# Feed-forward projections as seven products of quarter blocks

## What was changed

From round 2 on, a projection piece is seen as a 2 x 2 grid of quarter blocks: A11 to A22 of the weights (first digit: gate or up, second: half of the 1024 features), B11 to B22 of h (first digit: half of the features, second: half of the tokens). Seven products of sums of these blocks give the four quarters of the result, each product over 4 x 128 features with 256 tokens. GpSimd forms the four weight sums of each piece (S1 to S4) in the buffer val, ScalarE and VectorE split A22, the sums and A11, A12 apart, and VectorE forms four sums over h (T1 to T4) once a stage, in the rows of the norm's gain and offset, which are loaded later. After each product VectorE or ScalarE combines the PSUM banks in SBUF; Silu and product then run on halves. The storage of the hidden values moves into a part of the constants, which GpSimd writes again after the first stage.

```diff
@@ -120,19 +120,44 @@
 AT = {p: n for n, p in enumerate(PIECES)}
 
 
+SEVEN = 2
+def seven(n):
+    stage, what, i = PIECES[n]
+    return stage[:3] == "ffn" and what in "ab" and i >= SEVEN
+BLOCK = {"a": {"A22": 0, "S": 1, "A1": 5}, "b": {"A1": 4, "A22": 7, "S": 8}}
 def _slots():
 
 
     where, before, last = [], [], {}
     for n, (stage, what, i) in enumerate(PIECES):
         if stage[:3] == "ffn" and what == "o" and i < ROUNDS - 1:
-            s = SLOTS
-            before.append(last[s] if i else AT[stage, "a", 0])
+            s, blocks = SLOTS, ["rows"]
+            before.append(last["rows"] if i else AT[stage, "a", 0])
+        elif seven(n):
+            s, blocks = None, list(range(0, 7) if what == "a" else range(7, 12))
+            before.append(max(last.get(b, -1) for b in blocks if i == SEVEN or b not in (4, 5)))
+            blocks += [] if what == "a" else [4, 5]
         else:
-            s = min(range(SLOTS), key=lambda s: last.get(s, -1))
-            before.append(last.get(s))
+            s = min(range(SLOTS), key=lambda s: max(last.get(4 * s + b, -1) for b in range(4)))
+            blocks = range(4 * s, 4 * s + 4)
+            m = max(last.get(b, -1) for b in blocks)
+            before.append(None if m < 0 else m)
         where.append(s)
-        last[s] = n
+        for b in blocks:
+            last[b] = n
     return where, before
 
 
...
+H_BLOCK = {"B11": (0, 0), "B12": (0, 1), "B21": (1, 0), "B22": (1, 1)}
+T_BLOCK = {"T2": 0, "T4": 1, "T3": 2}
+S_BLOCK = {"S3": 0, "S1": 1, "S4": 2, "S2": 3}
+PRODUCTS = (("A11", "B11", 0), ("S2", "T2", 1), ("S1", "T1", 2), ("S3", "T3", 3),
+            ("A12", "B21", 1), ("S4", "B22", 2), ("A22", "T4", 3))
...
+def h_block(k, stage, x):
+    if x in T_BLOCK:
+        return k.t_hi[stage][:, T_BLOCK[x], :, :], k.t_lo[stage][:, T_BLOCK[x], :, :]
+    half, c = H_BLOCK["B12" if x == "T1" else x]
+    return k.h_hi[:, 4 * half:4 * half + 4, HALF[c]], k.h_lo[:, 4 * half:4 * half + 4, HALF[c]]
...
+def w_block(k, n, x):
+    if x == "A22":
+        return w_blocks(k, n, "A22", 1)
+    unit, at, count = ("S", S_BLOCK[x], 4) if x[0] == "S" else ("A1", int(x[2]) - 1, 2)
+    return tuple(w[:, at * T:(at + 1) * T] for w in w_blocks(k, n, unit, count))
...
+def tensor_seven(k, stage, r, s):
+    pe, n, prior = k.nc.tensor, AT[stage, "ab"[s], r], before_seven(stage, r, s)
+    pe.wait_ge(*k.at("w_lo", n))
+    for x, (a, b, bank) in enumerate(PRODUCTS):
+        if x < 4:
+            event = ("f_p1", "f_c11", "f_c12", "f_c21")[x]
+            pe.wait_ge(*(k.at(event, prior) if prior else k.at("f_h", (stage, r - 1, 1))))
+        else:
+            pe.wait_ge(*k.at(("f_u", "f_e", "f_g")[x - 4], (stage, r, s)))
+        if x == 1 and not prior:
+            pe.wait_ge(*k.at("t_lo", (stage, "T3")))
+        if x == 2 and not prior:
+            pe.wait_ge(*k.at("t_lo", (stage, "T1")))
+        (wh, wl), (xh, xl) = w_block(k, n, a), h_block(k, stage, b)
+        for kk in range(4):
+            w = slice(kk * P, (kk + 1) * P)
+            ins = three(k, k.bank[bank][:, 0:256], wh[:, w], wl[:, w], xh[:, kk, :], xl[:, kk, :],
+                        kk == 0, kk == 3)
+        if x < 6:
+            ins.then_inc(*k.up("f_p", (stage, r, s, x)))
+    ins.then_inc(*k.up("used", n))
...
     for r in range(1, ROUNDS):
         for s, what in enumerate("ab"):
             n = AT[stage, what, r]
+            if r >= SEVEN:
+                tensor_seven(k, stage, r, s)
+                continue
...
+def scalar_t(k, stage, x):
+    sc = k.nc.scalar
+    sc.wait_ge(*k.at("t_sum", (stage, x)))
+    if x == "T1":
+        sc.wait_ge(*k.at("used", AT[stage, "b", SEVEN - 1]))
+        sc.wait_ge(*k.at("t_sum", (stage, "T3")))
+    value, hi, lo = t_place(k, stage, x)
+    sc.activation(hi, value, ACT.Copy).then_inc(*k.up("t_hi", (stage, x)))
...
+def vector_t_rest(k, stage, x):
+    ve = k.nc.vector
+    ve.wait_ge(*k.at("t_hi", (stage, x)))
+    value, hi, lo = t_place(k, stage, x)
+    ve.tensor_tensor(lo, value, hi.bitcast(F32), SUB).then_inc(*k.up("t_lo", (stage, x)))
...
+def vector_t_sum(k, stage, x):
+    ve = k.nc.vector
+    out = t_sum(k, x).rearrange("p a (b n) -> p (a b) n", n=256)
+    plus, minus = {"T1": ("B11", "B12"), "T2": (None, "B22"), "T4": (None, "B21"), "T3": ("B22", "B12")}[x]
+    mh, ml = (y.bitcast(F32) for y in h_block(k, stage, minus))
+    if plus:
+        ph, pl = (y.bitcast(F32) for y in h_block(k, stage, plus))
+        ve.tensor_tensor(out, ph, mh, SUB).then_inc(*k.dve.up())
+        ve.wait_ge(*k.dve.at())
+        ve.tensor_tensor(out, out, pl, ADD).then_inc(*k.dve.up())
+    else:
+        source = t_sum(k, "T1" if x == "T2" else "T2").rearrange("p a (b n) -> p (a b) n", n=256)
+        ve.scalar_tensor_tensor(out, source, -1.0, mh, MULT, SUB).then_inc(*k.dve.up())
+    ve.wait_ge(*k.dve.at())
+    ve.tensor_tensor(out, out, ml, SUB).then_inc(*k.up("t_sum", (stage, x)))
...
+def gpsimd_sums(k, stage, r, s):
+    po, n, prior = k.nc.gpsimd, AT[stage, "ab"[s], r], before_seven(stage, r, s)
+    po.wait_ge(*k.at(f"loaded{buffer(n)}", n))
+    po.wait_ge(*(k.at("w_s", AT[stage, "ab"[prior[2]], prior[1]]) if prior else k.at("h_lo", (stage, 1, 3))))
+    a11, a12, a21, a22 = (raw_block(k, n, half, c) for c in range(2) for half in range(2))
+    po.tensor_tensor(sum_block(k, "S1"), a21, a22, ADD).then_inc(*k.pool.up())
+    po.wait_ge(*k.pool.at())
+    po.tensor_tensor(sum_block(k, "S2"), sum_block(k, "S1"), a11, ADD).then_inc(*k.pool.up())
+    po.tensor_tensor(sum_block(k, "S3"), a11, a21, ADD).then_inc(*k.pool.up())
+    po.wait_ge(*k.pool.at())
+    po.tensor_tensor(sum_block(k, "S4"), sum_block(k, "S2"), a12, ADD).then_inc(*k.up("sums", n))
...
+def scalar_unit_a22(k, n):
+    sc = k.nc.scalar
+    sc.wait_ge(*k.at(f"loaded{buffer(n)}", n))
+    sc.wait_ge(*k.at("used", BEFORE[n]))
+    sc.activation(wide_view(w_blocks(k, n, "A22", 1)[0]), raw_block(k, n, 1, 1), ACT.Copy
+                  ).then_inc(*k.up("u_hi", (n, "A22")))
...
+def scalar_unit_s(k, n):
+    sc, (stage, what, r) = k.nc.scalar, PIECES[n]
+    sc.wait_ge(*k.at("sums", n))
+    if what == "a" and r > SEVEN:
+        sc.wait_ge(*k.at("f_p", (stage, r - 1, 1, 1)))
+    sc.activation(w_blocks(k, n, "S", 4)[0], k.sums, ACT.Copy).then_inc(*k.up("u_hi", (n, "S")))
...
+def scalar_unit_a1(k, n):
+    sc, (stage, what, r) = k.nc.scalar, PIECES[n]
+    if what == "b":
+        sc.wait_ge(*k.at("f_p", (stage, r, 0, 1)))
+    elif r > SEVEN:
+        sc.wait_ge(*k.at("f_p", (stage, r - 1, 1, 4)))
+    sc.activation(wide_view(w_blocks(k, n, "A1", 2)[0]), a1_raw(k, n), ACT.Copy).then_inc(*k.up("u_hi", (n, "A1")))
...
+def vector_unit_s(k, n, half):
+    ve, x = k.nc.vector, slice(half * 2 * T, (half + 1) * 2 * T)
+    ve.wait_ge(*k.at("u_hi", (n, "S")))
+    hi, lo = (w[:, x] for w in w_blocks(k, n, "S", 4))
+    ins = ve.tensor_tensor(lo, k.sums[:, x], hi.bitcast(F32), SUB)
+    if half:
+        ins.then_inc(*k.up("w_s", n))
...
+def vector_mid(k, stage, r, s, x):
+    ve, key = k.nc.vector, (stage, r, s)
+    u, c22, e, p1 = k.f_c[stage][:, 0, :], k.f_c[stage][:, 1, :], k.f_h[:, s, HALF[1]], k.f_h[:, s, HALF[0]]
+    ve.wait_ge(*k.at("f_p", key + (x + 1,)))
+    if x == 0:
+        ve.wait_ge(*k.at("f_p1", key))
+        ve.tensor_tensor(u, p1, k.bank[1][:, 0:256], ADD).then_inc(*k.up("f_u", key))
+    elif x == 1:
+        ve.wait_ge(*k.at("f_u", key))
+        ve.tensor_tensor(e, u, k.bank[2][:, 0:256], ADD).then_inc(*k.up("f_e", key))
+    else:
+        ve.wait_ge(*k.at("f_e", key))
+        ve.tensor_tensor(c22, e, k.bank[3][:, 0:256], ADD)
+        ve.tensor_tensor(u, u, k.bank[3][:, 0:256], ADD).then_inc(*k.up("f_g", key))
...
+def vector_c11(k, stage, r, s):
+    ve, key, p1 = k.nc.vector, (stage, r, s), k.f_h[:, s, HALF[0]]
+    ve.wait_ge(*k.at("f_p", key + (4,)))
+    ve.tensor_tensor(p1, p1, k.bank[1][:, 0:256], ADD).then_inc(*k.up("f_c11", key))
...
+def vector_products(k, stage, r, s):
+    ve, key, c = k.nc.vector, (stage, r, s), k.f_c[stage]
+    ve.wait_ge(*k.at("used", AT[stage, "ab"[s], r]))
+    ve.wait_ge(*k.at("f_g", key))
+    ve.tensor_tensor(c[:, 0, :], c[:, 0, :], k.bank[3][:, 0:256], ADD).then_inc(*k.up("f_c21", key))
+    ve.wait_ge(*k.at("f_c21", key))
+    for t, event in enumerate(("f_x1", "f_x2")):
+        ve.wait_ge(*k.at(event, key))
+        x = k.f_h[:, s, HALF[t]]
+        ins = ve.scalar_tensor_tensor(x, x, -0.5, c[:, t, :], MULT, MULT)
+    ins.then_inc(*k.up("f_h", key))
...
+def scalar_first(k, stage, r, s):
+    sc = k.nc.scalar
+    sc.wait_ge(*k.at("oh_lo", (stage, r - 1, s)))
+    sc.wait_ge(*k.at("f_p", (stage, r, s, 0)))
+    sc.activation(k.f_h[:, s, HALF[0]], k.bank[0][:, 0:256], ACT.Copy).then_inc(*k.up("f_p1", (stage, r, s)))
...
+def scalar_products(k, stage, r, s):
+    sc, key = k.nc.scalar, (stage, r, s)
+    for t in range(2):
+        sc.wait_ge(*k.at(("f_c11", "f_c12")[t], key))
+        x = k.f_h[:, s, HALF[t]]
```

(273 more changed lines are left out.)

## What the kernel has to compute

```python
def swiglu(x, w_in, w_out):                 # w_in 1024 x 5632, w_out 2816 x 1024
    gate, up = jnp.split(x @ w_in, 2, axis=-1)
    return (jax.nn.silu(gate) * up) @ w_out
...
    for i in range(DEPTH):                  # DEPTH = 2
        h = layer_norm(DN_ALPHA * h + 0.5 * swiglu(h, ffn_w_in[i, 0], ffn_w_out[i, 0]), ln_g[i, 0], ln_b[i, 0])
        ...                                 # a mixer (gla, then retention) and its norm
        h = layer_norm(DN_ALPHA * h + 0.5 * swiglu(h, ffn_w_in[i, 1], ffn_w_out[i, 1]), ln_g[i, 2], ln_b[i, 2])
```

## Baseline

| | before |
|---|---|
| median of three runs | 2796.12 us |
| the profiled execution, its span | 2795.88 us, 2794.4 us |
| TensorE busy, mean granted clock | 2713.3 us (97%), 0.993 |
| VectorE busy | 1479.5 us (53%) |
| ScalarE busy | 900.3 us (32%) |
| GpSimd busy | 77.1 us (3%) |
| share of the chain that ended last | PE 86%, DVE 9%, ACT 2% |

### Its profile

How to read it: one execution, slowest core, us unless ns; L and a number is a source line. 1 busy time by engine, 2 the same in 40 slices (tenths; PEclk the granted TensorE clock), 3 DMA queues, 4 the chain that set the end, 5 groups by cost and what they waited for, 6 DMA issues and landing times.

```text
span 2794.4 us, 32889 instructions
## 1 busy us (share of the span) xinstructions
PE 2713.3 (97%) x14083; PEld 2265.6 (81%) x14083; DVE 1479.5 (53%) x1783; ACT 900.3 (32%) x1214; POOL 77.1 (3%) x75
## 2 busy tenths in 40 slices
PE   5999999999999999999999999999999999999998
PEld 5777877678888887878888888888889789888886
DVE  5888644455444465455444464444643643754445
ACT  3444455553222225443222232222232232322221
POOL 1112000010000000000000000000000000000000
PEclk9999999999999999999999999999999999999999
DMA  7443211223333222223333333333222222233320
GB/s 264 137 151 122 76 61 61 75 62 105 106 91 91 91 81 77 85 61 116 110 94 103 91 106 91 91 91 112 95 83 99 76 73 94 77 105 107 105 91 30
DMA packets 298019, 267.95 MB, mean 96 GB/s; under 512 B 10567, under 2 KB 272977, under 8 KB 296593
## 3 DMA queue, kind: packets, MB, share of 16 engines
q1 hardware_dynamic: 294640, 256.98, 29.7%
q0 software_dynamic: 2368, 6.64, 0.7%
q10 hardware_dynamic: 864, 2.23, 0.2%
HBM read 263.72 MB, written 2.10 MB: 95 GB/s over the span
## 4 chain that ended last, share of the span: by engine, by line
PE 86%; DVE 9%; ACT 2%; issue 1%; DMA 1%; SPq 0%; ACTq 0%; DVEq 0%
PE psum L321 16%; PE psum L323 16%; PE psum L322 16%; PE psum L388 7%; PE psum L390 7%; PE psum L389 7%; PE psum L365 3%; PE psum L367 3%; PE psum L366 3%; DVE w_lo L306 1%; DVE acc L484 1%; PE psum L2755 1%; PE psum L2309 1%; DVE stat L633 1%; DVE acc L643 1%
## 5 line engine op out<-in xcount | busy, mean ns | idle before, releaser
L321 PE MATMUL psum<-h_hi,w_hi 128*128 128x512 f32 (+1 forms) x2288 | 860.6, 376 | 13.0 <-DVE h_lo L596 5.1
L323 PE MATMUL psum<-h_hi,w_lo 128*128 128x512 f32 (+1 forms) x2288 | 843.3, 369 | 0.0
L322 PE MATMUL psum<-h_lo,w_hi 128*128 128x512 f32 (+1 forms) x2288 | 842.6, 368 | 0.0
L306 DVE TENSOR_TENSOR w_lo<-w_raw,w_hi 128x2048 fp32r<-128x2048 f32 x174 | 399.2, 2296 | 239.7 <-ACT w_hi L301 230.1
L321 PEld LDWEIGHTS psum<-h_hi,w_hi 128*128 128x128 f32 x2288 | 434.4, 190 | 88.3 <-issue 17.7
L322 PEld LDWEIGHTS psum<-h_lo,w_hi 128*128 128x128 f32 x2288 | 434.6, 190 | 72.4 <-issue 5.1
L323 PEld LDWEIGHTS psum<-h_hi,w_lo 128*128 128x128 f32 x2288 | 433.8, 190 | 72.2
L484 DVE SCALAR_TENSOR_TENSOR acc<-psum,acc 128x512 f32<-128x512 f32 x416 | 280.6, 688 | 189.7 <-PE psum L390 189.6
L301 ACT ACTIVATE w_hi<-w_raw 128x2048 fp32r<-128x2048 f32 x176 | 335.0, 1908 | 103.6 <-PE psum L390 42.1
L852 DVE SCALAR_TENSOR_TENSOR f_hffn<-f_sffn,psum 128x512 f32<-128x512 f32 x88 | 60.5, 687 | 507.3 <-ACT f_sffn L820 507.3
L820 ACT ACTIVATE f_sffn<-psum 128x512 f32<-128x512 f32 x88 | 52.6, 598 | 688.2 <-PE psum L323 688.2
(11 more groups left out here) (382 smaller groups left out, 3425.3 us busy)
## 6 DMA issues: line engine op xcount, KB each, us to landing
w_raw<-in_ffn_w_in SPq DMA_DIRECT2D x176, 512.0 KB, 5.1
w_raw<-in_ffn_w_out SPq DMA_DIRECT2D x88, 512.0 KB, 4.4
w_raw<-in_ret_w_in SPq DMA_DIRECT2D x48, 512.0 KB, 4.6
ada_raw<-in_ada_w SPq DMA_DIRECT2D x32, 512.0 KB, 4.6
w_raw<-in_odd_w_in SPq DMA_DIRECT2D x32, 512.0 KB, 5.1
w_raw<-in_even_w_in SPq DMA_DIRECT2D x24, 512.0 KB, 7.2
w_raw<-in_gla_w_in SPq DMA_DIRECT2D x24, 512.0 KB, 4.7
ada_first<-in_ada_w SPq DMA_DIRECT2D x8, 1024.0 KB, 9.3
```

The lines of the kernel that those rows point to most:

```text
L306: k.nc.vector.tensor_tensor(k.lo(n), k.w_raw[:, buffer(n), :], k.hi(n).bitcast(F32), SUB).then_inc(*k.up("w_lo", n))
L321: k.nc.tensor.matmul(out, ws, xs, start=first, stop=False)
L322: k.nc.tensor.matmul(out, ws, xl, start=False, stop=False)
L323: return k.nc.tensor.matmul(out, wl, xs, start=False, stop=last)
```

## Forecast, written ahead of the run

TensorE was taken to bound the feed-forward stages: 58 us saved by shorter pieces, minus 16 at stage entries, 4 for later weight splits and 4 in steady rounds, gives 34 us less. Predicted 2762 us, range 2741 to 2788 us.

## Timing with the edit

The edit hardly moved the run time (-0.4%).

After the change the kernel takes 2784.03 us (2782.03 to 2785.65, six runs) against 2795.62 us before: a ratio of 0.996, 95% interval 0.9948 to 0.9973, 11.6 us faster. The prediction was 2762 us with 2741 us as its lower and 2788 us as its upper bound: the time lies inside the range and the direction was right, but the gain is a third of the forecast 34 us.

The account below looks back on a forecast made before the run.

Parts of the forecast that it names:

- TensorE sets the time and each of 72 projection pieces gets 0.8 us shorter: Feed-forward stages, rounds 2 to 10: pieces fall from 10.9 to 10.1 us, all on the path, 58 us less.
- steady rounds stay at TensorE's pace with VectorE fuller: Steady rounds: VectorE busy about 25.5 us of 31, leaving one to three microseconds of slack at each wait between products.
- the 10 us of the forecast: Each steady round: GpSimd's eight additions of 1.3 us each, 10 us in all.
- The deduction of 4 us for lost tenths in steady rounds: Steady rounds: a few tenths lost per round, 4 us taken off the gain.
- The strongest way to the other side: Rounds: VectorE, slowed by GpSimd or strict order, bounds at over 33 us, 2810 us total; slower by over 0.2%: 0.09.
- the entry costs some 4 us a stage, 16 us in all, by VectorE's sums over h: Stage entry: about 17 us of VectorE sums and splits delay round 2's weights about 1 us, second product's sum 2.
- the next stage's entry pays 4 us for later weight splits: Entry of the next stage: later weight splits cost perhaps 1 us each, 4 us in all.

## Review

### Why the prediction was right in direction and wrong in size

**The main cause.** The change saves 57 us by shorter rounds and loses about 45 us, nearly all at the entries of the four stages, to GpSimd's weight sums for round 2, the first round that works with seven products. With all weight sums cut to one column the kernel took 2742.5 us, with only those of round 2 cut likewise 2742.5 us, with the whole change 2784.0 us. The sums of round 2 cost 41.5 us.

**That TensorE sets the time and each of 72 projection pieces gets 0.8 us shorter: right.** Three 256-column matmuls take 0.36 us against 0.68 us for three of 512 columns, so 84 of them take 10.1 us and 48 of the wide ones 10.9 us. A round fell from 32.64 to 31.06 us, forecast were 31.

**That steady rounds stay at TensorE's pace with VectorE fuller: right.** With the weight sums of round 3 and later at full size and those of round 2 cut, the kernel took 2742.5 us, as long as with none. GpSimd's eight additions took 13.8 us a round (498 us in 36 rounds), not the 10 us of the forecast, at no cost there. The deduction of 4 us for lost tenths in steady rounds was not needed. The strongest way to the other side, VectorE as the bound of each round at over 33 us, did not come.

**That the entry costs some 4 us a stage, 16 us in all, by VectorE's sums over h: this step failed.** The entries cost over 40 us, not 16, and the mechanism was wrong too. The prediction had the weights of round 2 about 1 us late and the second product's sum about 2 us late, by VectorE's load alone. The trace has no wait of TensorE for the first weights; it waited 4.0 us a stage for that sum, for another reason, and 1.6 us a stage for the first accumulations of the out product, of which the prediction says nothing. Without the sums over h the kernel took 2768.8 us, 15.3 us less; that this is close to 16 is chance, as the wait that went was the one for the accumulations; and with the weight sums gone and the sums over h in place the kernel came within 4 us of the whole 57. The prediction followed VectorE's list in order with each instruction at its undisturbed length, and did not follow the engine that feeds it. Three things were left out:

- The chain through GpSimd. A round projects two weight pieces, a and b, and the sums of piece b share one buffer with those of piece a. They start only when piece a's are split, take 6.6 us, and both ScalarE and VectorE had their splits in line ahead of the sum that TensorE needed for its fifth product. In ffn01, one of the four stages, VectorE idled 4.5 us for them, up to 1323.7 us, and TensorE then waited 3.0 us, up to 1326.5; in four stages it waited 16.1 us. Moving these splits behind the first combinations, with no work removed, took the kernel to 2766.5 us, 17.5 us less, most of it by less half clock. Taking away the sums over h instead left this wait at 15.2 us.
- The two engines beside each other. With piece a's weight sums of round 2 alone at full size, which fall beside VectorE's sums over h, the kernel took 2753.2 us, 11 us above the one without weight sums. VectorE's split of 512 columns went from 0.69 to 1.79 us and of 2048 from 2.29 to 2.80 us, its first accumulations came late, and TensorE waited 7.0 us for them. Either load alone does not make this wait: it is gone without the weight sums (2742.5 us) and gone without the sums over h (2768.8 us). The prediction named GpSimd's slowing of VectorE, but only as a risk to whole rounds. The Trainium skill, "SBUF — State Buffer", section "SBUF: two separate sides", says that VectorE and GpSimd have one pair of ports in common, which a VectorE instruction with two SBUF inputs or a GpSimd instruction that reads SBUF holds from start to end while the other stands still. The trace agrees: beside GpSimd's additions VectorE's instructions with two operands in SBUF grew, by up to nearly one undisturbed addition (1.1 us against 1.3 us), while one that reads PSUM kept its 0.68 us.
- The clock. Behind the stalls the granted clock of TensorE was 0.50, 1.2 instead of 2.4 GHz, for some 3 us after the first stall of ffn01 and some 10 us after the second, while it was at work again. In the other three stages the first stall had no such effect and the second one brought some 3 to 10 us of it. Over the four entries this adds 17 us to 25 us of idle time. The Trainium skill, "TensorE: Matmul & The Clock Gate", section "What's actually happening", says that TensorE's clock passes a gate which lets through all pulses or half of them; the trace agrees, with 1.00 and 0.50 on either side of each fall and values between them only in stretches that hold a change. The sum in the prediction priced a wait at its own length; here a microsecond of waiting cost about 1.7 (42 over 25) on the average.

**That the next stage's entry pays 4 us for later weight splits: not tested by itself.** The run without weight sums is 53 us below before, 4 us short of the 57 us of the steady rounds. That leaves room for it, and also for the short wait of 2.2 us for the next of the sums between products. But TensorE's waits for splits of whole weight pieces are nearly the same before and after the change (2.2 and 1.9 us in both, and 0.3 us more after it), so the trace does not show this term.

**What stays open.** The sums of piece b cost 31 us (2784.0 with everything, 2753.2 with piece a's alone). The order of the splits explains 17.5 us of them. The other 13 us were not taken apart: with the splits moved TensorE waits 11.0 us for piece b's weights, whose sums still end late, and with the splits moved and the sums over h cut to one column as well the kernel took 2755.7 us, again 13 us above the kernel without weight sums, with 8.7 us of this wait. That the length of the chain causes it is argued, not shown. In ffn01 the four additions took 6.6 us, where four undisturbed ones would take 4 x 1.3 us. How much a second buffer for them would bring was not tried. Nor does any run show why the same kind of stall was followed by half clock at some entries and not at others.
